# First FFN of a hybrid decoder layer: tile pairs as seven block products, and a new share of the side work

## What was changed

Three of the 22 pairs stay as they were. For the other 19 the pair of weight tiles (gate, up) and the two token halves are taken as a 2 by 2 block matrix each, in the input dimension and the tokens, and the four result blocks are made from seven block products (Strassen's scheme in the variant with few additions). A block product has 4 k steps, 3 matmuls each. Four sums of token blocks are made once; three sums of weight blocks are made per pair on VectorE, and rounded on ScalarE like the gate tile and one up quarter, with the low parts on VectorE. ScalarE keeps two products, VectorE makes five sums of 260 columns on the way out of PSUM. The weights' split now has four entries. GpSimd only multiplies gate by up and makes the low part; ScalarE rounds. In the three plain pairs and the down projection, ScalarE rounds the weights and VectorE makes the low part. The core of the diff:

```diff
+CLASSIC, ENTRIES = 3, 4
...
+class Halved:
+    HK = DK // 2
...
+    def wait_slot(self, eng, entry):
+        if entry >= ENTRIES:
+            eng.wait_ge(self.used, entry - ENTRIES + 1)
...
+    def act_tile(self, act, u, kn):
+        raw, (hi, _) = self.wait_raw(act, u["w"])[:, 0:kn], self.halves_of(u["entry"], kn)
+        self.wait_slot(act, u["entry"])
+        self.nc.scalar.activation(hi, raw, ACT.Copy).then_inc(self.high, 1)
+    def dve_tile(self, dve, u, kn, high=False):
+        raw, (hi, lo) = self.wait_raw(dve, u["w"])[:, 0:kn], self.halves_of(u["entry"], kn)
+        if high:
+            self.nc.vector.tensor_copy(hi, raw).then_inc(self.high, 1)
+        dve.wait_ge(self.high, u["n"] + 1)
+        self.nc.vector.tensor_tensor(lo, raw, hi.bitcast(F32), ALU.subtract).then_inc(self.wide.split_done, 1)
...
+    def product(self, out, wh, wl, hi, lo, start, stop, shared=False):
+        self.nc.tensor.matmul(out, wh, hi, start=start, stop=False, skip_group_check=shared)
+        self.nc.tensor.matmul(out, wh, lo, start=False, stop=False, skip_group_check=shared)
+        return self.nc.tensor.matmul(out, wl, hi, start=False, stop=stop, skip_group_check=shared)
...
+    def dve_forms(self, dve, a, b, i):
+        nc = self.nc
+        one, two = slice(0, HALF), slice(HALF, TOK)
+        if i == 0:
+            nc.vector.tensor_tensor(a[:, :, one], a[:, :, one], a[:, :, two], ALU.subtract).then_inc(self.formed, 1)
+        if i == 1:
+            nc.vector.tensor_tensor(a[:, :, two], b[:, :, two], a[:, :, two], ALU.subtract).then_inc(self.formed, 1)
+        if i == 2:
+            dve.wait_ge(self.formed, 2)
+            nc.vector.scalar_tensor_tensor(b[:, :, two], a[:, :, one], -1.0, b[:, :, two], ALU.mult, ALU.subtract).then_inc(self.formed, 1)
+        if i == 3:
+            dve.wait_ge(self.formed, 3)
+            nc.vector.scalar_tensor_tensor(b[:, :, one], b[:, :, two], -1.0, b[:, :, one], ALU.mult, ALU.subtract).then_inc(self.formed, 1)
...
+    def act_form(self, act, a, b, i):
+        act.wait_ge(self.formed, i + 1)
+        self.nc.scalar.activation(self.fh[:, i], self.form(a, b, i), ACT.Copy).then_inc(self.form_high, 1)
+    def dve_form_low(self, dve, a, b, i):
+        dve.wait_ge(self.form_high, i + 1)
+        self.nc.vector.tensor_tensor(self.fl[:, i], self.form(a, b, i), self.fh[:, i].bitcast(F32), ALU.subtract).then_inc(self.form_low, 1)
...
+    def dve_sums(self, dve, u):
+        nc, n, s = self.nc, u["n"], u["w"] % RAW_DEPTH
+        self.wait_raw(dve, u["w"])
+        self.wait_raw(dve, u["w"] + 1)
+        a11, a12, a21, _ = self.tiles_of(u)
+        if n:
+            dve.wait_ge(self.sum_low, 2 * n)
+        both = self.wide.raw[:, s:s + 2].rearrange("p s (b k) n -> p (s b) (k n)", b=2)[:, 0:4:3]
+        out = self.sums[:].rearrange("p (i j) k n -> p i j (k n)", i=2)[:, :, 0]
+        twice = a21.rearrange("p k n -> p (k n)")[:, None].broadcast_to([P, 2, self.HK * P])
+        nc.vector.tensor_tensor(out, both, twice, ALU.add).then_inc(self.chained, 1)
+        dve.wait_ge(self.chained, 2 * n + 1)
+        nc.vector.tensor_tensor(self.sums[:, 3], self.sums[:, 2], a11, ALU.add).then_inc(self.chained, 1)
+        dve.wait_ge(self.chained, 2 * n + 2)
+        nc.vector.tensor_tensor(self.sums[:, 1], self.sums[:, 3], a12, ALU.add).then_inc(self.summed, 1)
+    def sum_pair(self, u, which):
+        entry, at = (u["s12"], 2) if which == "s12" else (u["s34"], 0)
+        hi, lo = self.halves_of(entry)
+        return entry, self.sums[:, at:at + 2].rearrange("p s k n -> p (s k) n"), hi, lo
+    def act_high(self, act, u, what):
+        n = u["n"]
+        if what == "gate":
+            raw = self.wait_raw(act, u["w"])
+            self.wait_slot(act, u["gate"])
+            self.nc.scalar.activation(self.halves_of(u["gate"])[0], raw, ACT.Copy).then_inc(self.high_act, 1)
+        if what in ("s12", "s34"):
+            act.wait_ge(self.summed, n + 1)
+            entry, src, hi, _ = self.sum_pair(u, what)
+            self.wait_slot(act, entry)
+            self.nc.scalar.activation(hi, src, ACT.Copy).then_inc(self.sum_high, 1)
+        if what == "corner":
+            self.wait_raw(act, u["w"] + 1)
+            if n >= 2:
+                act.wait_ge(self.p4_mm, n - 1)
+            self.nc.scalar.activation(self.dh[:, n % 2], self.tiles_of(u)[3], ACT.Copy).then_inc(self.corner_high, 1)
+    def dve_low(self, dve, u, what):
+        nc, n = self.nc, u["n"]
+        if what == "gate":
+            dve.wait_ge(self.high_act, n + 1)
+            hi, lo = self.halves_of(u["gate"])
+            nc.vector.tensor_tensor(lo, self.wide.raw[:, u["w"] % RAW_DEPTH], hi.bitcast(F32), ALU.subtract).then_inc(self.wide.split_done, 1)
+        if what in ("s12", "s34"):
+            dve.wait_ge(self.sum_high, 2 * n + (1 if what == "s12" else 2))
+            _, src, hi, lo = self.sum_pair(u, what)
+            nc.vector.tensor_tensor(lo, src, hi.bitcast(F32), ALU.subtract).then_inc(self.sum_low, 1)
+        if what == "corner":
+            dve.wait_ge(self.corner_high, n + 1)
+            nc.vector.tensor_tensor(self.dl[:, n % 2], self.tiles_of(u)[3], self.dh[:, n % 2].bitcast(F32), ALU.subtract)\
+              .then_inc(self.wide.split_done, 1)
+    def pe_pair(self, pe, u, hi, lo):
+        n, t, HK = u["n"], u["t"], self.HK
+        X, Y, Z, W = self.ring.half(t, 0), self.ring.half(t, 1), self.ring.half(t + 1, 0), self.ring.half(t + 1, 1)
+        gate, s12, s34 = (self.halves_of(u[e]) for e in ("gate", "s12", "s34"))
+        corner = self.dh[:, n % 2], self.dl[:, n % 2]
+        plain = lambda row, half: [(self.columns(hi, row * HK + k, half), self.columns(lo, row * HK + k, half)) for k in range(HK)]
+        form = lambda i: [(self.fh[:, i, k], self.fl[:, i, k]) for k in range(HK)]
+        def block(out, weights, at, moving, start):
+            for k, (mh, ml) in enumerate(moving):
+                mm = self.product(out, weights[0][:, at + k], weights[1][:, at + k], mh, ml, start and k == 0, k == HK - 1, True)
+            return mm
+        index = self.wide.units[u["w"]][2]
+        self.ring.claim(pe, t)
+        pe.wait_ge(self.wide.split_done, index + 1)
+        block(X, gate, 0, plain(0, 0), True).then_inc(self.p1_mm, 1)
+        if n == 0:
+            pe.wait_ge(self.form_low, 1)
+        pe.wait_ge(self.sum_low, 2 * n + 1)
+        block(Y, s12, 0, form(0), True).then_inc(self.p5_mm, 1)
+        if n == 0:
+            pe.wait_ge(self.form_low, 4)
+        self.ring.claim(pe, t + 1)
+        block(Z, s12, HK, form(2), True).then_inc(self.used, 1)
+        pe.wait_ge(self.p1_out, n + 1)
+        block(X, gate, HK, plain(1, 0), False).then_inc(self.used, 1)
+        pe.wait_ge(self.p5_out, n + 1)
+        pe.wait_ge(self.sum_low, 2 * n + 2)
+        block(Y, s34, HK, plain(1, 1), False).then_inc(self.p3_mm, 1)
+        pe.wait_ge(self.u2_out, n + 1)
+        block(Z, s34, 0, form(1), False).then_inc(self.used, 1)
+        pe.wait_ge(self.wide.split_done, index + 2)
+        block(W, corner, 0, form(3), True).then_inc(self.p4_mm, 1)
+    def act_keep(self, act, u, which):
+        n, half = u["n"], 0 if which == "p1" else 1
+        made, kept, out = (self.p1_mm, self.p1, self.p1_out) if which == "p1" else (self.p5_mm, self.p5, self.p5_out)
+        act.wait_ge(made, n + 1)
+        if n >= 2:
+            act.wait_ge(self.c22_out, n - 1)
+        self.nc.scalar.activation(kept[:, n % 2], self.ring.half(u["t"], half), ACT.Copy).then_inc(out, 1)
+    def act_gate_first(self, act, u, gate):
+        act.wait_ge(self.used, u["gate"] + 1)
+        self.nc.scalar.activation(gate[:, 0:HALF], self.ring.half(u["t"], 0), ACT.Silu).then_inc(self.c11_out, 1)
+    def act_gate_second(self, act, u, gate, gated):
+        self.ring.was_read(act, u["t"])
+        self.nc.scalar.activation(gate[:, HALF:TOK], gate[:, HALF:TOK], ACT.Silu).then_inc(gated, 1)
+    def dve_u2(self, dve, u):
+        n = u["n"]
+        dve.wait_ge(self.used, u["s12"] + 1)
+        dve.wait_ge(self.p1_out, n + 1)
+        self.nc.vector.tensor_tensor(self.u2, self.ring.half(u["t"] + 1, 0), self.p1[:, n % 2], ALU.add).then_inc(self.u2_out, 1)
+    def dve_gate_second(self, dve, u, gate):
+        n = u["n"]
+        dve.wait_ge(self.p3_mm, n + 1)
+        dve.wait_ge(self.u2_out, n + 1)
+        dve.wait_ge(self.c11_out, n + 1)
+        self.ring.read(self.nc.vector.tensor_tensor(gate[:, HALF:TOK], self.ring.half(u["t"], 1), self.u2, ALU.add), u["t"])
+    def dve_up(self, dve, u, up):
+        nc, n, t = self.nc, u["n"], u["t"]
+        dve.wait_ge(self.used, u["s34"] + 1)
+        nc.vector.tensor_tensor(self.u3, self.ring.half(t + 1, 0), self.p1[:, n % 2], ALU.add).then_inc(self.u3_out, 1)
+        dve.wait_ge(self.u3_out, n + 1)
+        dve.wait_ge(self.p5_out, n + 1)
+        nc.vector.scalar_tensor_tensor(up[:, HALF:TOK], self.u3, -1.0, self.p5[:, n % 2], ALU.mult, ALU.subtract).then_inc(self.c22_out, 1)
```

(257 more changed lines are left out.)

102 lines of the change are left out of this document (80 added, 22 removed).

## What the kernel has to compute

```python
def swiglu_ffn(x, g, wg, wu, wd):
    h = rms_norm(x, g)
    return (jax.nn.silu(h @ wg) * (h @ wu)) @ wd

x = x + 0.5 * swiglu_ffn(x, ffn1_norm, ffn1_wg, ffn1_wu, ffn1_wd)     # FFN1, this change
p = rms_norm(x, mix_norm) @ w_in                                      # projection
y_a = rwkv7_branch(p[...]); y_b = fox_attention(p[...])               # two mixers
x = x + (sigmoid(g_a) * (y_a @ w_o_a) + sigmoid(g_b) * (y_b @ w_o_b)) @ w_out
x = x + 0.5 * swiglu_ffn(x, ffn2_norm, ffn2_wg, ffn2_wu, ffn2_wd)     # FFN2
```

## Where the time went without the edit

| What | Value |
|---|---|
| Median of 3 runs | 992.58 us (991.88 to 993.35) |
| Profiled execution | 993.01 us |
| Span of the profiled core (core 3, the slowest) | 991.2 us |
| PE matmul busy in the span | 847.7 us (86%) |
| VectorE busy | 553.0 us (56%) |
| ScalarE busy | 291.8 us (29%) |
| GpSimd busy | 248.2 us (25%) |
| Mean granted TensorE clock, core 3 | 0.878 |

### Profiler output for the unedited kernel

One profiled execution on the slowest core, in us unless ns is written; L12 is line 12 of the kernel. 1 busy time (PEld: TensorE's weight loads), 2 busy tenths in 40 slices (PEclk: granted clock), 3 DMA queues, 4 the chain that ended last, 5 costly groups with the idle time before them and its releaser, 6 DMA issues. The chain is left out here.

```text
span 991.2 us, 15390 instructions; the slowest of 8 cores (971.1 to 991.2 us)
## 1 busy us (share of the span) xinstructions
PE 847.7 (86%) x6526; PEld 746.4 (75%) x6526; DVE 553.0 (56%) x717; ACT 291.8 (29%) x436; POOL 248.2 (25%) x179
## 2 busy tenths in 40 slices
PE   0999999999999999669987988895498976868887
PEld 0999999999999999569887976773387743545544
DVE  4634445434553445637463655428832258879996
ACT  4201001001010102312268325543400054455543
POOL 0433422333323343360000001002302123314333
PEclk9999999999999999879997995775555577979999
DMA  8132233232233223333123301003302189959890
GB/s 257 46 104 86 85 90 102 86 98 76 87 106 104 78 75 105 84 111 101 49 64 107 98 7 55 1 1 101 113 7 75 46 257 333 335 165 326 292 322 26
DMA packets 34941, 115.48 MB, mean 117 GB/s; under 512 B 5928, under 2 KB 6824, under 8 KB 34872
## 3 DMA queue, kind: packets, MB, share of 16 engines
q1 hardware_dynamic: 31656, 105.01, 33.4%
q0 software_dynamic: 3072, 9.44, 3.4%
q10 hardware_dynamic: 144, 0.04, 0.0%
HBM read 113.60 MB, written 0.87 MB: 115 GB/s over the span
## 5 line engine op out<-in xcount | busy, mean ns | idle before, releaser
L242 PE MATMUL ring_f<-f_nh,wide_hi_f 128*128 128x260 f32 x704 | 200.1, 284 | 7.9 <-DVE f_nl L312 6.4
L244 PE MATMUL ring_f<-f_nh,wide_lo_f 128*128 128x260 f32 x704 | 199.9, 284 | 0.0
L243 PE MATMUL ring_f<-f_nl,wide_hi_f 128*128 128x260 f32 x704 | 199.4, 283 | 0.0
L228 DVE CAST wide_hi_f<-wide_raw 128x1024 fp32r<-128x1024 f32 (+1 forms) x68 | 47.2, 694 | 193.8 <-PE ring_f L244 193.8
L242 PEld LDWEIGHTS ring_f<-f_nh,wide_hi_f 128*128 128x128 f32 x704 | 133.7, 190 | 8.8 <-issue 7.2
L244 PEld LDWEIGHTS ring_f<-f_nh,wide_lo_f 128*128 128x128 f32 x704 | 133.6, 190 | 0.0
L243 PEld LDWEIGHTS ring_f<-f_nl,wide_hi_f 128*128 128x128 f32 x704 | 133.5, 190 | 0.0
L230 DVE TENSOR_TENSOR wide_lo_f<-wide_raw,wide_hi_f 128x1024 fp32r<-128x1024 f32 (+1 forms) x68 | 127.7, 1878 | 2.3
L1914 DVE TENSOR_TENSOR stream_lo<-stream_raw,stream_hi 128x1024 fp32r<-128x1024 f32 x61 | 102.6, 1714 | 18.5 <-ACT stream_hi L1907 11.5
L242 PE MATMUL ring_f<-f_hh,wide_hi_f 128*128 128x260 f32 x352 | 99.7, 283 | 1.1 <-POOL f_hl L445 1.1
L243 PE MATMUL ring_f<-f_hl,wide_hi_f 128*128 128x260 f32 x352 | 99.3, 282 | 0.0
(11 more groups left out here) (386 smaller groups left out, 1543.7 us busy)
## 6 DMA issues: line engine op xcount, KB each, us to landing
wide_raw<-in_up SPq DMA_DIRECT2D x44, 512.0 KB, 3.5
stream_raw<-in_up SPq DMA_DIRECT2D x35, 512.0 KB, 5.9
wide_raw<-in_w_in SPq DMA_DIRECT2D x27, 512.0 KB, 3.9
stream_raw<-in_down SPq DMA_DIRECT2D x21, 512.0 KB, 5.5
wide_raw<-in_down SPq DMA_DIRECT2D x16, 448.0 KB, 3.4
stream_raw<-in_w_gate SPq DMA_DIRECT2D x12, 512.0 KB, 10.5
stream_raw_early<-in_up SPq DMA_DIRECT2D x9, 512.0 KB, 5.3
wide_raw<-in_down SPq DMA_DIRECT2D x8, 512.0 KB, 3.5
```

The lines of the kernel that those rows point to most:

```text
L228: self.nc.vector.tensor_copy(hi, raw).then_inc(self.rounded, 1)
L242: self.nc.tensor.matmul(out, wh, hi[:, k, c], start=k == 0, stop=False)
L243: self.nc.tensor.matmul(out, wh, lo[:, k, c], start=False, stop=False)
L244: return self.nc.tensor.matmul(out, wl, hi[:, k, c], start=False, stop=k == kn - 1)
```

## A guess before measuring

TensorE was taken to bound the first FFN, with VectorE's added work slightly above its pace per pair: 992.6 - 27.3 (matmuls saved) + 7 (lag reaching TensorE) = about 972 us, range 963 to 986.

## Timing with the edit

Run time went down by 2.8%.

The changed kernel takes 964.42 us (median of 9 runs) against 992.26 us (median of 10 runs of the kernel before, measured beside it): a ratio of 0.9715, 95% interval 0.9698 to 0.9733, so about 28 us less.

The account below looks back on a forecast made before the run.

Parts of the forecast that it names:

- The saving on the path: First FFN: 12 of 96 matmuls fall away in each of 19 pairs, 228 x 0.1197 = 27.3 us, all on TensorE's path.
- Some 7 us of lag reach TensorE: In the 19 pairs, VectorE falls behind TensorE, 14 us in all; after the room at handovers some 7 us delay TensorE.
- Three terms: VectorE's 10.8 us per pair: operations (1.23 us per 1024 elements, 0.42 per 260 columns), 1.3 us beside GpSimd, 0.4 us handovers.
- the wait for GpSimd: Per pair, GpSimd works two times 1.34 us with VectorE at about half speed meanwhile, adding 1.3 us to VectorE.
- 0.4 us for handovers: An addition of 0.4 us per pair to VectorE's work, for the handovers.
- the lag builds up within a part and the down projection clears it: VectorE's lag builds up over a part's 5, 7 and 7 pairs; the down projection, where VectorE has time, clears it.
- The ends of the parts stay as they were: At the ends of the FFN's parts nothing was expected to change; no gain or loss was counted.
- The strongest way to the other side: VectorE and ScalarE handovers inside a pair stall TensorE: 12 us instead of 11.5, about 1002 us; slower by over 0.2%: 0.06.
- half speed beside GpSimd: While GpSimd works in a pair, VectorE goes at about half speed, costing VectorE another 1.3 us per pair.

## Looking back

### Why the time came out 8 us below the prediction, and inside its range

The kernel was predicted at 972 us, with 963 to 986 as the range, and took 964.42 us.

- **The saving on the path was right.** TensorE was busy all the time in the first FFN, so each matmul that falls away is worth its cadence: 12 of 96 in each of 19 pairs, 228 x 0.1197 = 27.3 us. The page after has exactly 228 matmuls fewer, and TensorE is busy for 70.50 of 70.50 us among the pairs. With one block product per pair made twice, so that there were eight again and all the rest of the change in place, the kernel took 990.4 us, 26 us more. This is the main cause. In the traces the pairs take 26.65 us less, a little under 27.3, because a matmul in them now takes 0.1200 us from start to start for 0.1196 before; why is not traced.
- **"Some 7 us of lag reach TensorE" failed, by its size.** The step was that VectorE's new work takes longer per pair than TensorE's, 10.8 us against 10.05, that this lateness (the lag) adds up from pair to pair, and that half of it stalls TensorE. Nothing of it stalled TensorE in the pairs. Measured are 10.31 against 10.08 us, so the lag grows by 0.24 us per pair and not by 0.75. Three terms were too large. An operation that follows another without a wait takes less than its recorded duration, since the next starts before its recorded end: 1.14 us for 1.22 with 1024 elements, 0.34 for 0.42 with 260 columns. Of the wait for GpSimd (1.3 us were counted for two operations) only one hits VectorE, about 1.0 us; beside the other it reads PSUM or idles. And 0.4 us for handovers were hardly there. One term was missing, 0.83 us idle for ScalarE.
- **What sets the pace of the side work is a loop, not VectorE's sum.** VectorE's last sums of a pair release GpSimd's product of gate and up, that releases ScalarE's rounding, and ScalarE, after two more operations, rounds the gate tile that VectorE waits for. With two more VectorE operations (0.7 us per pair) in front of that wait the period stayed 10.32 us and the kernel took 963.93 us, nothing more. With the same two on the loop, its period went from 10.31 to 10.99 us and the kernel took 973.8 us. GpSimd's product is itself held up in this loop, by VectorE's first sum of weights: it takes 2.16 us where it takes 1.31 undisturbed. An order that keeps the two apart might shorten the loop by up to 0.85 us, an estimate that no run tested.
- **That the lag builds up within a part and the down projection clears it was right**, and it explains why 0.24 us per pair cost nothing. The tightest place is where ScalarE copies the second block product that it keeps out of PSUM, since TensorE may not write that bank again before. The room there, 2.3 us in the first pair of the third part, falls to 0.88, 0.64 and 0.40 us in the fourth, fifth and sixth, the last that prepares a successor pair. With the loop at 10.99 us TensorE does wait there, for the first time in the third pair, and in the three after it it idles about 0.6 us each time.
- **"The ends of the parts stay as they were" was off by 1.4 us.** The last hidden tile of a part (gate times up, split for the down projection) now takes GpSimd two operations and ScalarE one, where GpSimd did all three: 3.4 us from the product's start to the low part's end, for 4.1. TensorE's waits for it at the starts of the down projections fell from 1.8 to 0.5 us in all (as the weight loads show them), and the first tiles of the three down projections from 17.76 to 16.40 us in the trace of core 3. Another 0.53 us lie ahead of the first changed pair there; on core 1 that stretch grew, from 37.87 to 39.56 us, so it is not put down to the change. With the new side work alone and all pairs plain the kernel took 990.37 and 990.77 us, 2 us less than before.
- **The side work did cost TensorE about 0.6 us, at a place that the prediction did not name.** In the parts of 7 the first tile of the down projection takes 5.32 and 5.34 us, and 5.03 with eight block products per pair, where TensorE did not wait. VectorE makes two low parts for the down projection ahead of the last pair's sums, which end 0.94 us after TensorE's first matmul of the down projection, for 0.63 us with eight products. This is not the lag of the loop: before these low parts VectorE had waited 2.5 us for TensorE.
- **The strongest way to the other side, stalls in the handovers out of PSUM that make a pair 12 us, did not come**: not one interval between matmuls in the pairs of the changed kernel exceeds 0.14 us. The order of the blocks puts two others between a product and its reuse.

In sum, 26.65 us in the pairs, 1.35 us at the starts of the down projections and 0.53 us ahead of the first changed pair are the 28.5 us in the trace of the FFN; the medians of the times differ by 28 us. The prediction had 27.3 less 7.

### What to carry to other kernels

Where one engine is busy all the time at a steady cadence, the work taken from it is worth count times cadence, and the question that is left is whether the added work closes a loop longer than its new period. Look for the loop over all engines, not for the sum of one: two operations were free at one place in the order and cost 9 us some operations later. A loop that is slightly too slow is harmless as long as the lag that it gathers until the next pause stays under the room that the tightest handover has at the start: in this kernel that was 2.3 us, of which 0.40 us was left.

### What the runs showed of the hardware that was not expected

The prediction took VectorE to go at half speed beside GpSimd. In the traces the one that comes later waits for the other. VectorE's first sum (1024 elements, both inputs in SBUF) starts at 92.98 us and takes its usual 1.22 us, and GpSimd's product, started at 93.19, takes 2.16 us for the usual 1.31. It ends at 95.35. VectorE's next sum, of 512 elements, starts at 94.23 and takes 1.69 us for the 0.69 of the one after it, which has the same shape. The kernel before fits this too: its low part of a tile, begun 0.06 us after a GpSimd operation of 1.31 us, took 2.33 us for 1.23 alone, the rest of GpSimd's time and then about one full operation. The Trainium skill, "SBUF — State Buffer", section "SBUF: two separate sides", says that the port pair is an exclusive lock for a whole instruction and that the loser fully blocks; the trace agrees, 1.69 for 0.69 us. The same page of the Trainium skill, section "Who interferes with whom", states that a VectorE instruction with at most one SBUF input, outside the modes that use two ports, doesn't contend; the trace agrees here too: the sum out of PSUM at 96.56 takes 0.42 us with GpSimd's second operation running from 96.11 to 97.81, as it does without.
